# An eight-core hybrid decoder layer: weight and unit loads of the odd pairs of raw places issued by GpSimd's queue

**Trace summary.** One profiled execution on the slowest core, in us unless ns is written; L12 is line 12 of the kernel. 1 busy time (PEld: TensorE's weight loads), 2 busy tenths in 40 slices (PEclk: granted clock), 3 DMA queues, 4 the chain that ended last, 5 costly groups with the idle time before them and its releaser, 6 DMA issues.

```text
span 389.5 us, 4825 instructions; the slowest of 8 cores (385.6 to 389.5 us)
## 1 busy us (share of the span) xinstructions
PE 360.3 (93%) x1653; PEld 283.3 (73%) x1653; DVE 328.3 (84%) x563; ACT 192.0 (49%) x289; POOL 0.2 (0%) x4
## 2 busy tenths in 40 slices
PE   4279797999999999999999999999998999999992
PEld 2267686888888878888888576896667888888870
DVE  0688897788979998988788886989899999999947
ACT  2444327664454355354404263336298677777121
POOL 0000000000000000000000000000000000000000
PEclk9869999999999999999999999999999999999997
DMA  8899999999999999999999999999999999999901
GB/s 194 317 338 336 330 337 314 331 353 342 331 348 347 333 347 325 343 340 350 342 329 323 316 324 285 312 339 308 340 320 328 342 336 350 347 349 344 346 20 54
DMA packets 23810, 122.80 MB, mean 315 GB/s; under 512 B 2653, under 2 KB 2909, under 8 KB 14698
## 3 DMA queue, kind: packets, MB, share of 16 engines
q1 hardware_dynamic: 23642, 122.35, 94.1%
q10 hardware_dynamic: 144, 0.14, 0.2%
HBM read 121.96 MB, written 0.52 MB: 314 GB/s over the span
## 4 chain that ended last, share of the span: by engine, by line
PE 58%; DMA 26%; DVE 8%; SPq 4%; ACT 1%; issue 1%; DVEq 0%; ACTq 0%
DMA raw<-weights_dram 26%; PE banks L571 14%; PE banks L573 14%; PE banks L572 14%; PE banks L586 5%; PE banks L842 4%; SPq L545 4%; PE banks L948 3%; DVE w_lo L1275 3%; PE banks L653 1%; ACT w_hi L1007 1%; DVE raw L1281 1%; DVE x_own L1383 1%; DVE banks L1382 1%; DVE ln_s L1387 1%
## 5 line engine op out<-in xcount | busy, mean ns | idle before, releaser
L1275 DVE TENSOR_TENSOR w_lo<-raw,w_hi 128x1024 fp32r<-128x1024 f32 x130 | 154.1, 1221 | 15.0 <-ACT w_hi L1007 14.2
L1007 ACT ACTIVATE w_hi<-raw 128x1024 fp32r<-128x1024 f32 x130 | 132.0, 1054 | 59.9 <-DMA raw<-weights_dram 55.8
L571 PE MATMUL banks<-w_hi,h_hi_lo 128*128 128x512 f32 x264 | 106.4, 403 | 13.8 <-DVE w_lo L1275 13.2
L573 PE MATMUL banks<-w_hi,h_hi_lo 128*128 128x512 f32 x264 | 103.9, 393 | 0.0
L572 PE MATMUL banks<-w_lo,h_hi_lo 128*128 128x512 f32 x264 | 103.6, 392 | 0.0
L1281 DVE SCALAR_TENSOR_TENSOR raw<-raw,cond_row 128x1024 f32<-128x1024 f32 x72 | 86.6, 1220 | 12.5 <-DMA raw<-weights_dram 12.2
L571 PEld LDWEIGHTS banks<-w_hi,h_hi_lo 128*128 128x128 f32 x264 | 50.1, 190 | 25.9 <-issue 16.0
L573 PEld LDWEIGHTS banks<-w_hi,h_hi_lo 128*128 128x128 f32 x264 | 50.0, 189 | 10.9
L572 PEld LDWEIGHTS banks<-w_lo,h_hi_lo 128*128 128x128 f32 x264 | 50.2, 190 | 9.7
L571 PE MATMUL banks<-w_hi,a_hi 128*128 128x512 f32 x128 | 51.6, 403 | 1.9 <-issue 1.1
L573 PE MATMUL banks<-w_hi,a_lo 128*128 128x512 f32 x128 | 50.0, 391 | 0.0
(11 more groups left out here) (160 smaller groups left out, 251.6 us busy)
## 6 DMA issues: line engine op xcount, KB each, us to landing
raw<-weights_dram SPq DMA_DIRECT2D x71, 1024.0 KB, 18.4
raw<-weights_dram SPq DMA_DIRECT2D x88, 512.0 KB, 16.2
x_own<-x_dram SPq DMA_DIRECT2D x1, 512.0 KB, 5.5
x_halo<-x_dram SPq DMA_DIRECT2D x1, 512.0 KB, 7.1
out_dram<-x_own SPq DMA_DIRECT2D x2, 256.0 KB, 2.1
consts<-consts_dram ACTq DMA_DIRECT2D x1, 135.5 KB, 3.2
mask<-mask_dram SPq DMA_DIRECT2D x1, 128.0 KB, 17.4
gate_row<-rows_dram SPq DMA_DIRECT2D x1, 48.0 KB
```

The costliest lines, as they stand in the source:

```text
L571: pe.matmul(ps, st_hi, mv_hi, start=first, stop=False)
L573: return pe.matmul(ps, st_lo, mv_hi, start=False, stop=last)
L1007: act.activation(w_hi[:, i % SPLIT_SLOTS, :], raw_place(n), ACT.Copy).then_inc(s_hi, 1)
L1275: dve.tensor_tensor(w_lo[:, s, :], raw_place(n), w_hi[:, s, :].bitcast(F32), ALU.subtract).then_inc(s_lo, 1)
```

**Timings so far.**

| what | value |
|---|---|
| time, median of 3 runs | 407.27 us (395.31 to 421.64) |
| profiled execution: span of the slowest core | 389.5 us |
| spans of the 8 cores | 385.6 to 389.5 us |
| mean granted TensorE clock | 0.980 to 0.994 |
| busy: TensorE / VectorE / ScalarE / GpSimd | 360.3 / 328.3 / 192.0 / 0.2 us |
| DMA moved | 122.80 MB, mean 315 GB/s |
| packets' time on SyncE's queue, of 16 engines' span | 94.1% |
| share of the chain that ended last: PE / DMA / DVE / SyncE's queue | 58% / 26% / 8% / 4% |

**Reference program.**

```python
cond = jax.nn.silu(c)
mod = (cond @ w_ada[l] + b_ada[l])[:, None, :]
sh1, sc1, g1, sh2, sc2, g2, sh3, sc3, g3 = jnp.split(mod, N_MOD, axis=-1)

h = x * (1 + sc1) + sh1
x = layer_norm(DN_ALPHA * x + 0.5 * (1 + g1) * swiglu(h, ffn1_w_gate_up[l], ffn1_w_down[l]), ln1_g[l], ln1_b[l])

h = x * (1 + sc2) + sh2
proj = h @ w_in[l]
# proj is split in q, k, v, u, b_gate, c_gate
mix = jnp.concatenate([attn_out, conv_out], axis=-1) @ w_out[l]
x = layer_norm(DN_ALPHA * x + (1 + g2) * mix, ln2_g[l], ln2_b[l])

h = x * (1 + sc3) + sh3
x = layer_norm(DN_ALPHA * x + 0.5 * (1 + g3) * swiglu(h, ffn2_w_gate_up[l], ffn2_w_down[l]), ln3_g[l], ln3_b[l])
```

**Patch.** Loads whose first raw place lies in an odd pair of places (places 2-3, 6-7, 10-11, 14-15) are issued from GpSimd's queue, each after the same waits as before; the others stay with SyncE. Each queue keeps the order of the stream within its own loads. Places, sizes, the semaphores counted and the consumers are the same.

```diff
--- before.py
+++ after.py
@@ -522,47 +522,60 @@
 
         block = ctx.enter_context(nc.Block())
 
+        def wait_free(dma, n):
+
+            before = RAW_BEFORE[n]
+            if before is None:
+                pass
+            elif before >= N_PIECES:
+                dma.wait_ge(s_unit, UNIT_COUNT[before])
+            elif before in SPLIT_AT:
+                wait_lo(dma, before)
+            else:
+                wait_released(dma, before)
+
+        def load(dma, items):
+
+            for n in items:
+                wait_free(dma, n)
+            n, at = items[0], AT[items[0]]
+            if len(items) == 1:
+                dma.dma_start(raw_place(n), t["weights"][P * at:P * at + P]).then_inc(s_raw[RAW_SLOT[n]], 16)
+            else:
+                dma.dma_start(raw[:, RAW_SLOT[n]:RAW_SLOT[n] + 2, :].rearrange("p s n -> p (s n)"),
+                             t["weights"][P * at:P * at + 2 * P].rearrange("(p s) n -> p (s n)", s=2)
+                             ).then_inc(s_pair[RAW_SLOT[n] // 2], 16)
+
+
+        def on_pool(items):
+
+            return RAW_SLOT[items[0]] // 2 % 2 == 1
+
         @block.sync
         def _(sp):
-            def wait_free(n):
-
-                before = RAW_BEFORE[n]
-                if before is None:
-                    pass
-                elif before >= N_PIECES:
-                    sp.wait_ge(s_unit, UNIT_COUNT[before])
-                elif before in SPLIT_AT:
-                    wait_lo(sp, before)
-                else:
-                    wait_released(sp, before)
-
-            def load(items):
-
-                for n in items:
-                    wait_free(n)
-                n, at = items[0], AT[items[0]]
-                if len(items) == 1:
-                    sp.dma_start(raw_place(n), t["weights"][P * at:P * at + P]).then_inc(s_raw[RAW_SLOT[n]], 16)
-                else:
-                    sp.dma_start(raw[:, RAW_SLOT[n]:RAW_SLOT[n] + 2, :].rearrange("p s n -> p (s n)"),
-                                 t["weights"][P * at:P * at + 2 * P].rearrange("(p s) n -> p (s n)", s=2)
-                                 ).then_inc(s_pair[RAW_SLOT[n] // 2], 16)
-
             sp.dma_start(cond_in, t["cond"][:, :]).then_inc(s_crow, 16)
             sp.dma_start(x[OWN][:], t["x"][OWN]).then_inc(s_x, 16)
             sp.dma_start(x[HALO][:], t["x"][HALO]).then_inc(s_x, 16)
             rows_at = LOADS.index(LOAD_OF[gate_piece(FIRST + 2, 0)])
             for items in LOADS[:rows_at]:
-                load(items)
+                if not on_pool(items):
+                    load(sp, items)
             sp.dma_start(mask[:], t["mask"][:, :]).then_inc(s_mask, 16)
             sp.wait_ge(s_h, KT)
             sp.dma_start(rows_raw, t["rows"][:, :]).then_inc(s_rowsin, 16)
             for items in LOADS[rows_at:]:
-                load(items)
+                if not on_pool(items):
+                    load(sp, items)
             for i in range(2):
                 sp.wait_ge(s_store, i + 1)
                 sp.dma_start(out[:, HALF * i:HALF * (i + 1)], x[OWN][:, HALF * i:HALF * (i + 1)]).then_inc(s_done, 16)
             sp.wait_ge(s_done, 32)
+
+        @block.gpsimd
+        def _(pool):
+            for items in LOADS:
+                if on_pool(items):
+                    load(pool, items)
 
         @block.tensor
         def _(pe):
```

**After the run.** Run time went up by 1.8%.

The changed kernel takes 403.89 us (median of 4 runs, 402.50 to 419.55) beside 408.50 us for the kernel before (4 runs, 395.31 to 421.64). The medians mislead: some executions have cores whose granted clock falls, which then take 15 to 30 us longer before the change and 16 to 19 us after it, and the medians mix these with the others. Without them the ratio is 1.0182 (95% interval 1.0150 to 1.0215): **the change makes the kernel 1.8% slower, about 7 us.**

A forecast was written before the change was run, and what follows sets the result against it. TensorE (busy 360.3 of 389.5 us) and, from 10 to 80 us, the transfers bound the kernel; 1.6 us once, less up to 1 us, nothing late, gave +1 us on a median around 407.3, put at 406 us, 8 in 10 between 394 and 423.

The forecast's parts named there:

- the order of arrival: Early stretch: of two neighbouring loads the earlier can land one load later, once about 1.6 us, less up to 1 us.
- within 2%: Whole kernel: a time within 2% of the kernel before, chance 0.52; slower by over 2% had 0.34.
- the late part: From 290 to 375 us, TensorE busy 83.92 of 85 us: transfers have slack, so later landings cost nothing.
- TensorE and, early, the transfers bound the kernel: TensorE busy 360.3 of 389.5 us; transfers at a share of 0.91 to 1.00 from 10 to 80 us.
- A gain could at most be the 10 us: From 10 to 80 us: a gain needs a higher early rate, at most 10 us; faster by over 2%, 0.14.
- the competition with x: At the start: the first weights now compete with x for the transfer engines; no size of its own.
- The strongest way to slower: Transfer-bound part: GpSimd's loads land later, rate falls from 328 to 310 GB/s, some 15 us more, 422 us; no own chance.

**Why the prediction was wrong.**

The prediction said 406 us, +1 us or 0.2% from the order of arrival, and gave "within 2%" the highest chance. The median, 403.89 us, lies near that by luck: the medians are set more by the granted clock than by the kernel, and by them the change would even be a gain. At a like clock the kernel is 1.82% (1.50 to 2.15%) slower, about 7 us, clear of noise, where practically no change was forecast; whether it is more or less than 2% is not settled. Single cores lost up to 11 us. Two steps failed: the cost of the order of arrival was put at 1.6 us once and measured 4.8 us at the first split and about 8 us at 80 us, and the late part, which was to vanish in the slack, cost about 3 us more.

**The main cause** is that there are two queues, each with a backlog, so that a load needed now shares the transfer rate with loads needed later. With every load issued by GpSimd's queue in the order of the stream, so with all the bytes in the new kind of queue and one queue only, undisturbed cores (mean granted clock of 0.96 or more) took 393.9 us for 392.4 on the same chip (+1.5 us). With the loads divided between the queues they took 398.5 us for 387.4 (+11.1 us, chips not known), and on one chip, with GpSimd's queue held back until x had landed, 398.3 us for 387.4 (+10.9 us).

Step by step:

- *TensorE and, early, the transfers bound the kernel.* Right. In 20 to 40 us TensorE's busy time on core 3 fell from 19.37 to 14.53 us; TensorE was busy throughout from 80 to 210 us and had no place to win it back. The Trainium skill (DMA: Bandwidth & Descriptors, "Issuing engines are not separate DMA queues") states that DMAs run on the same 16 engines whoever starts them, and that several issuers save only issue time; the trace agrees in that the rate did not rise (325 GB/s from 80 to 290 us on core 3 for 335 before).
- *A gain could at most be the 10 us that TensorE idles from 10 to 80 us.* Read a little low: the windows of the slowest core give 7.6, 1.5 and 4.1 us, 13.2 us together. Nothing hung on it.
- *The order of arrival changes, and costs once about 1.6 us, less 1 us saved in issue.* The right mechanism with the wrong size, and not once. The first split came at 24.10 us for 19.26 us, 4.8 us later, and by 80 us the cores were 3.4 to 9.7 us behind, in the median 7.8 us. Dividing the opening alone cost 3.5 to 4.5 us in the end. The estimate took one neighbouring load as the delay; the term should have been what the other queue can put ahead. GpSimd's queue was free at 1.25 us and had issued seven loads of 512 KB by 5.0 us, beside 1 MB of x and the first units in SyncE's. The prediction named the competition with x and gave it no price. Holding GpSimd back until x had landed didn't help: the third unit then waited 3.90 us, and the kernel stayed 10.9 us slower than before.
- *Late, it vanishes in the slack.* This step failed. The slack was thin: before the change the transfers' share was 1.00 from 290 to 350 us, and only after that did they run ahead and end (by 370 us on core 5). It was used up: from 370 to 380 us they still moved 297 GB/s, ScalarE's split on core 3 waited 8.6 us for weights after 340 us, before not at all, and that core fell from 7.2 us behind after the mixer to 10.2 us at the end. On a chip whose TensorE ran at a mean clock of 0.85 to 0.91, and where transfers therefore had time to spare, the whole change cost 5.5 us and dividing only up to the mixer 4.7 us, so there this second loss was all but absent.
- *The strongest way to slower: the rate falls from 328 to 310 GB/s and eats the late slack, 422 us.* Half of it came: the mixer's rate fell from 329 to 309 GB/s (core 5) and the late slack went, but the loss was 7 to 11 us and not 15. The stretch that holds the mixer took 74.1 us on every core of both kernels, so there the lower rate cost nothing. On one chip everything in one GpSimd queue gave 315 to 323 GB/s in the mixer and two queues 297 to 312, so the lower rate goes with two queues and not with GpSimd's issue, though not all of it: with only the opening divided, and one queue of SyncE's from then on, undisturbed cores moved 315 and 318 GB/s there.

What stays open: how much of the loss in the first and in the second block comes of landing out of order and how much of the lower rate, and why two queues move fewer bytes in the mixer. Each run that divided only later loads had a stall where GpSimd's queue took over (dividing from the mixer on cost 7.2 us, of which this stall is a large part), and the chip whose clock was low hid this part.

**What to carry to other kernels.**

Where loads are consumed in a fixed order and the transfer engines are saturated, one queue in that order is worth more than a second issuer; here the second one saved nothing that counts, as the first had spent 132.4 us waiting for places to come free and not issuing. Before a stream is divided, count for each load needed soon how many bytes the other queue can already hold, and price that, not one neighbour. To find where a loss is made, follow one and the same instruction through both traces: by it the mixer, whose rate had fallen most, had lost nothing. And a point where one queue takes over from another costs of its own: with all loads after the first 32 moved to GpSimd's queue TensorE was busy 22.95 us between 40 and 80 us, for 36.97 before, while the transfers moved 320 GB/s.

**What the runs showed of the hardware.**

- GpSimd issued a load in 0.53 us and stopped after its first seven loads of 512 KB until 10.20 us (5.18 us, with no wait that the profile shows). No run changed that setting, so the limit is not shown. With everything on GpSimd's queue the loss was 1.5 us in all, so such stops cost no more than that.
- VectorE, busy 84% of the span, didn't hold up GpSimd's issue by much: with every load on GpSimd's queue 121.83 MB went through it, and the core moved 313 GB/s in the mean, for 315 before (core 0 of that run, and the slowest core before).
- The granted clock varied with the kernel too: with the opening by SyncE and the rest divided, half of the cores ran at a mean of 0.84 to 0.87 over the kernel and took 430 us, where in the kernel before on that chip 4 of 56 did. Whether the stall at the takeover is the cause was not tested.
